# A two-layer trunk whose implicit-filter network runs on both halves of the partitions

**Profile.** One profiled execution on the slowest core, in us unless ns is written; L12 is line 12 of the kernel. 1 busy time (PEld: TensorE's weight loads), 2 busy tenths in 40 slices (PEclk: granted clock), 3 DMA queues, 4 the chain that ended last, 5 costly groups with the idle time before them and its releaser, 6 DMA issues.

```text
span 1439.1 us, 17876 instructions
## 1 busy us (share of the span) xinstructions
PE 1289.8 (90%) x6608; PEld 754.8 (52%) x6608; DVE 656.8 (46%) x1369; ACT 354.2 (25%) x835; POOL 273.8 (19%) x291
## 2 busy tenths in 40 slices
PE   5899999999997898898999999999999789997872
PEld 1445656666645554444444565566664555554441
DVE  4646538597535221433144463769953522221112
ACT  1411121556511111111221111245650111111111
POOL 0200310000100442332230022000010044332232
PEclk8999999999997899999999999999999889999997
DMA  8814222446475889999971251343037589999984
GB/s 284 322 46 146 88 106 88 177 175 188 182 285 198 315 321 376 410 406 404 386 284 47 100 193 58 136 176 117 1 114 293 203 325 391 399 401 402 401 329 145
DMA packets 100837, 338.85 MB, mean 235 GB/s; under 512 B 30085, under 2 KB 34821, under 8 KB 75499
## 3 DMA queue, kind: packets, MB, share of 16 engines
q1 hardware_dynamic: 75208, 307.55, 54.9%
q0 software_dynamic: 15072, 16.85, 5.2%
q10 hardware_dynamic: 10468, 13.28, 2.6%
HBM read 326.16 MB, written 29.00 MB: 247 GB/s over the span
## 4 chain that ended last, share of the span: by engine, by line
PE 79%; DVE 9%; ACT 4%; issue 4%; DMA 2%; POOL 1%; SPq 0%; ACTq 0%; POOLq 0%; DVEq 0%
PE bank L520 72%; PE bank L805 2%; PE bank L916 2%; DVE pr_r L2207 2%; ACT pr_r L1545 2%; DVE pr_r L2210 1%; PE bank L641 1%; DMA big<-in_ada_w_dram 1%; POOL small L1625 1%; DVE small L2056 1%; DVE big L1785 1%; DMA x_tok<-x_rows 0%; DVE part L1946 0%; ACT ht_r L1471 0%; DVE ht_r L2051 0%
## 5 line engine op out<-in xcount | busy, mean ns | idle before, releaser
L520 PE MATMUL bank<-big,pr_r 128*64 128x256 f32 (+2 forms) x3032 | 425.1, 400 | 43.5 <-DVE pr_r L2210 22.6
L520 PEld LDWEIGHTS bank<-big,pr_r 128*64 128x64 f32 (+1 forms) x3032 | 254.6, 152 | 183.6 <-issue 95.2
L520 PE MATMUL bank<-big,ht_r 128*128 128x512 f32 (+3 forms) x832 | 315.4, 557 | 3.3 <-ACT ht_r L1498 2.2
L520 PEld LDWEIGHTS bank<-big,ht_r 128*128 128x128 f32 (+1 forms) x832 | 147.6, 190 | 133.6 <-issue 119.2
L520 PE MATMUL bank<-big 128*128 128x256 f32 (+4 forms) x496 | 163.0, 466 | 8.7 <-ACT big L1345 3.6
L1700 POOL DMA_INDIRECT x_rows<-ht_r,slot_i x64 | 102.1, 1595 | 321.8 <-DVE ht_r L2213 306.9
L2207 DVE TENSOR_TENSOR pr_r<-pr_r,bank 64x256 f32<-64x256 f32 x65 | 27.5, 423 | 218.9 <-ACT pr_r L1545 213.9
L1545 ACT ACTIVATE pr_r<-bank 64x256 f32<-64x256 f32 x64 | 24.1, 377 | 404.1 <-PE bank L520 404.1
L520 PEld LDWEIGHTS bank<-big 128*128 128x128 f32 (+2 forms) x496 | 89.8, 192 | 47.8 <-issue 25.0
L2213 DVE SCALAR_TENSOR_TENSOR ht_r<-bank,mix_r,mod 128x512 f32<-128x512 f32 x65 | 48.8, 751 | 132.6 <-PE bank L520 132.6
L520 PE MATMUL bank<-ht_r,big 128*128 128x512 f32 x192 | 84.8, 604 | 1.4 <-ACT ht_r L1372 1.4
(11 more groups left out here) (308 smaller groups left out, 1250.3 us busy)
## 6 DMA issues: line engine op xcount, KB each, us to landing
big<-in_moe_w_gate_dram SPq DMA_DIRECT2D x59, 1024.0 KB, 17.9
big<-in_moe_w_up_dram SPq DMA_DIRECT2D x59, 1024.0 KB, 22.5
big<-in_moe_w_down_dram SPq DMA_DIRECT2D x59, 1024.0 KB, 25.3
big<-in_ada_w_dram SPq DMA_DIRECT2D x16, 3072.0 KB, 11.5
big<-in_w_in_dram SPq DMA_DIRECT2D x4, 3072.0 KB, 14.1
big<-in_w_out_dram SPq DMA_DIRECT2D x4, 2048.0 KB, 8.6
mod<-in_ada_b_dram SPq DMA_DIRECT2D x12, 512.0 KB, 9.9
x_tok<-in_moe_w_gate_dram SPq DMA_DIRECT2D x6, 1024.0 KB, 15.8
```

The lines of the kernel that those rows point to most:

```text
L520: return nc.tensor.matmul(o, l, r, start=start, stop=stop)
```

**Old kernel.**

| what | value |
|---|---|
| median of 3 runs | 1445.69 us (1445.01 to 1451.64) |
| the profiled execution's own time | 1440.89 us |
| span of its trace | 1439.1 us |
| TensorE busy, share of the span | 1289.8 us, 90% |
| VectorE / ScalarE / GpSimd busy | 656.8 / 354.2 / 273.8 us |
| mean granted TensorE clock | 0.963 of full speed |
| HBM read | 326.16 MB |

**Reference program.**

```python
c_act = silu(c)
for l in range(2):
    mod = (c_act @ ada_w[l] + ada_b[l])            # 1024 -> 6144, used as six vectors of 1024
    h = rms_norm(x, ln1_g[l]) * (1 + sc1) + sh1
    cols = h @ w_in[l]
    ...                                            # three attention groups
    y_d = hyena_mixer(cols_d, ...)                 # convolves with the filters below
    x = x + g1 * (mix @ w_out[l])
    x = x + g2 * hier_moe(rms_norm(x, ln2_g[l]) * (1 + sc2) + sh2)

# the filters of one layer: 512 positions, 33 features each, width 64
h = sin(freq[0] * (z @ w1 + b1))                   # 512x33 @ 33x64
h = sin(freq[1] * (h @ w2 + b2))                   # 512x64 @ 64x64
h = sin(freq[2] * (h @ w3 + b3))
filt = (h @ w4) * window                           # 512x64 @ 64x1024, four tiles of 128 positions
```

**Modification.** The 512 positions are split in two halves of 256: the first half's network runs on partitions 0 to 63, the second's on 64 to 127. Weights, biases and frequencies of the network, and `w4`, are loaded twice, once for each half. In layer 0 the second half's small loads are issued on ScalarE's queue, ahead of its first activation; `w4`'s second copy is issued on SyncE's queue between the first copy and the window. Each layer's product becomes two of 256 columns; the VectorE and ScalarE operations work on 128 x 256 in place of 64 x 512. In TensorE's program order of layer 0, the third layer comes before chunk 0's product, and filter tiles 0, 1 and 2 before chunk 1's; chunk 0's sum moves behind tiles 0 and 1, and its `mod_take` behind VectorE's work on them. ScalarE's third sine moves ahead of its copy of chunk 0's parts. In layer 1 the same loads are all on SyncE's queue.

```diff
+        def load_network(q, l, half):
+            for w, name, n in ((hw1, "hy_w1", 33), (hw2, "hy_w2", 64), (hw3, "hy_w3", 64)):
+                q.dma_start(w[upper(half, n), :], of_layer(name, l)).then_inc(net_in, 16)
...
+        def load_positions(q, half):
+            q.dma_start(zT[upper(half, 33), :], a["k_z"][:, half * (S // 2):(half + 1) * (S // 2)]).then_inc(z_in, 16)
+        def network_product(nc, b, j, half):
+            n = 64 if j else 33
+            return nc.tensor.matmul(b[upper(half, 64), 0:S // 2], (hw1, hw2, hw3)[j][upper(half, n), :],
+                                    (mlp_h if j else zT)[upper(half, n), :], start=True, stop=True)
...
                     network(1)
                     pe.wait_ge(rep_ready, 1)
-                    mod_parts_sum("ada", 0)
                     pe.wait_ge(mlp_ready, 2)
                     network(2)
+                    mod_parts_sum("ada", 0)
+                    pe.wait_ge(mlp_ready, 3)
+                    pe.wait_ge(hy_in, 16 * 3)
+                    filter_rows(0)
+                    filter_rows(1)
                     pe.wait_ge(ones_set, 1)
                     mod_sum(0)
-                    pe.wait_ge(mlp_ready, 3)
-                    pe.wait_ge(hy_in, 16 * 2)
-                    filter_rows(0)
-                    filter_rows(1)
+                    filter_rows(2)
                     mod_parts_sum("ada", 1)
                     b = A.bank("fp")
-                    filter_rows(2)
                     filter_sums(b, 0)
...
             def load_filters(l):
-                sp.dma_start(w4, of_layer("hy_w4", l)).then_inc(hy_in, 16)
+                for half in range(2):
+                    sp.dma_start(w4[upper(half, 64), :], of_layer("hy_w4", l)).then_inc(hy_in, 16)
                 sp.dma_start(window, a["k_window"].rearrange("(t p) c -> p t c", p=P)).then_inc(hy_in, 16)
...
+            load_network(act, 0, 1)
+            load_positions(act, 1)
             act.wait_ge(c_in, 16)
             A_(c_act, c_sb, ACT.Silu).then_inc(c_ready, 1)
...
                     sine(0)
                     sine(1)
+                    sine(2)
                     part_evac("ada", 0)
-                    sine(2)
...
-                        took(TS(mlp_y, b[0:64, :], hb[:, j:j + 1], hf[:, j:j + 1], ALU.add, ALU.mult))
+                        took(TS(mlp_y, b[:, 0:S // 2], hb[:, j:j + 1], hf[:, j:j + 1], ALU.add, ALU.mult))
                         reduce_angle(step, mlp_y, mlp_k).then_inc(sin_in, 1)
-                    v.wait_ge(mod_in, 16 * 4)
-                    mod_take(0)
                     for t in range(NT):
+                        if t == 2:
+                            v.wait_ge(mod_in, 16 * 4)
+                            mod_take(0)
```

More of the change, by code:

```diff
@@ L172, in trunk @@
         mixT = at(ht_r, 0, 6, S)
-        window, w4, zT = ar(12288, NT, CH), ar(13312, D, rows=64), ar(14336, S, rows=33)
+        window, w4, zT = ar(12288, NT, CH), ar(13312, D), ar(14336, S // 2)
         bias_b, s_b = ar(14848, S), ar(15360, S)
-        mlp_y, mlp_k, mlp_h = (ar(15872 + 512 * j, S, rows=64) for j in range(3))
+        mlp_y, mlp_k, mlp_h = (ar(15872 + 512 * j, S // 2) for j in range(3))
         f_even, f_odd = ar(15872, S), ar(16384, S)
@@ L236, in trunk @@
         c_act, c_full = sm(KT), sm(KT)
-        hw1, hw2, hw3 = sm(64, 33), sm(64, 64), sm(64, 64)
-        hb, hf = sm(3, 64), sm(3, 64)
+        hw1, hw2, hw3 = sm(64), sm(64), sm(64)
+        hb, hf = sm(3), sm(3)
         conv_w, conv_b = sm(18), sm(6)
@@ L511, in row_of @@
             return a[name][bass.ds(l, 1)]
+        upper = lambda half, n: slice(64 * half, 64 * half + n)
+        def load_network(q, l, half):
+            for w, name, n in ((hw1, "hy_w1", 33), (hw2, "hy_w2", 64), (hw3, "hy_w3", 64)):
+                q.dma_start(w[upper(half, n), :], of_layer(name, l)).then_inc(net_in, 16)
+            for j, name in enumerate(("hy_b1", "hy_b2", "hy_b3")):
+                q.dma_start(hb[upper(half, 64), j:j + 1], row_of(name, l).rearrange("a n -> n a")).then_inc(net_in, 16)
+            q.dma_start(hf[upper(half, 64), :], of_layer("hy_sin_freq", l).rearrange("j n -> n j")).then_inc(net_in, 16)
+        def load_positions(q, half):
[4 more added lines that the diff above has]
+                                    (mlp_h if j else zT)[upper(half, n), :], start=True, stop=True)
         ctx.enter_context(nc.allow_non_contiguous_dma(reason="vectors of a few KB with one element on a partition"))
@@ L550, in network @@
                     def network(j):
-                        mm(V.bank(f"f{j}")[0:64, :], (hw1, hw2, hw3)[j], mlp_h if j else zT).then_inc(ready_v, 1)
+                        b = V.bank(f"f{j}")
+                        network_product(nc, b, j, 0)
+                        network_product(nc, b, j, 1).then_inc(ready_v, 1)
                     def filter_rows(t):
@@ L556, in filter_rows @@
                             b = V.bank(f"h{t}{d}")
-                            mm(b[:, :], mlp_h[:, t * P:(t + 1) * P], w4[:, d * S:(d + 1) * S]).then_inc(ready_v, 1)
+                            r = upper(t // 2, 64)
+                            mm(b[:, :], mlp_h[r, t % 2 * P:(t % 2 + 1) * P], w4[r, d * S:(d + 1) * S]).then_inc(ready_v, 1)
                     def filter_sums(b, t):
@@ L563, in filter_sums @@
                         last.then_inc(ready_a if t == NT - 1 else sq_used, 1)
-                    pe.wait_ge(net_in, 16 * 7)
-                    pe.wait_ge(z_in, 16)
+                    pe.wait_ge(net_in, 16 * 14)
+                    pe.wait_ge(z_in, 32)
                     network(0)
@@ L964, in next_filter @@
                         else:
-                            pe.wait_ge(net_in, 16 * 7 * (l + 2))
-                            pe.wait_ge(z_in, 16 * (l + 2))
-                        return mm(b[0:64, :], (hw1, hw2, hw3)[j], mlp_h if j else zT)
+                            pe.wait_ge(net_in, 16 * 14 * (l + 2))
+                            pe.wait_ge(z_in, 32 * (l + 2))
+                        network_product(nc, b, j, 0)
+                        return network_product(nc, b, j, 1)
                     if what == "row":
@@ L970, in next_filter @@
                         pe.wait_ge(mlp_ready, 3 * (l + 1) + 3)
-                        pe.wait_ge(hy_in, 16 * 2 * (l + 2))
-                        return mm(b[:, :], mlp_h[:, t * P:(t + 1) * P], w4[:, d * S:(d + 1) * S])
+                        pe.wait_ge(hy_in, 16 * 3 * (l + 2))
+                        r = upper(t // 2, 64)
+                        return mm(b[:, :], mlp_h[r, t % 2 * P:(t % 2 + 1) * P], w4[r, d * S:(d + 1) * S])
                     if what == "square":
@@ L1114, in _ @@
             sp.dma_start(c_sb, a["c"].rearrange("b (p k) -> p (b k)", k=KT)).then_inc(c_in, 16)
-            load_network(0)
-            load_positions()
+            load_network(sp, 0, 0)
+            load_positions(sp, 0)
             load_chunk(("ada", 0), 0)
@@ L1141, in layer @@
                     if c == OUT[0] and l + 1 < DEPTH:
-                        load_network(l + 1)
+                        for half in range(2):
+                            load_network(sp, l + 1, half)
                         load_conv(l + 1)
@@ L1239, in layer @@
                     if e == 11 and l + 1 < DEPTH:
-                        load_positions()
+                        for half in range(2):
+                            load_positions(sp, half)
                         load_filters(l + 1)
@@ L2218, in next_filter @@
                         j = which[0]
-                        TS(mlp_y, b[0:64, :], hb[:, j:j + 1], hf[:, j:j + 1], ALU.add, ALU.mult).then_inc(job_taken_v, 1)
+                        TS(mlp_y, b[:, 0:S // 2], hb[:, j:j + 1], hf[:, j:j + 1], ALU.add, ALU.mult).then_inc(job_taken_v, 1)
                         if j == 0:
```

**Effect.** The kernel needs nearly the same time, 0.40% more.

| | before | after the change |
|---|---|---|
| median of 15 runs each | 1445.84 us (1442.74 to 1451.64) | 1452.38 us (1446.41 to 1457.38) |
| ratio to before, 95% interval | | 1.0040 [1.0026, 1.0055] |
| the profiled execution's own time / span | 1440.89 / 1439.1 us | 1456.62 / 1454.6 us |
| mean granted TensorE clock of the profiled execution | 0.963 | 0.958 |
| TensorE / VectorE busy | 1289.8 / 656.8 us | 1295.3 / 647.7 us |

The kernel became 0.40% slower, about 6 us; predicted were 2 us less. VectorE did lose 9 us of work. The two spans differ by 15.5 us, far more than the medians: the profile of before caught an execution faster than all 15 timed ones, and the profile of after one slower than most.

The account below looks back on a forecast made before the run. The start was taken as bound by the three layers' alternation to about 28 us, then TensorE at half clock; 1.3 us left, the sum's 1.56 us and a possible kept clock were weighed to a 2 us gain: 1443.5 us, range 1438.5 to 1448.5.

Parts of the forecast that it names:

- third sine ends 5 us earlier: Layer 0's filter network: the third sine would end about 5 us earlier, near 23 us.
- VectorE's reduction falls from 2.12 to about 1.4 us: Filter network: the angle's three reduction steps on 128x256; with four other operations and the sine, 2 us saved per layer.
- The tiles wait for the window: Start of layer 0: window landing put off 0.75 us by w4's second copy; tiles near 26.9 us, not 28.23.
- Chunk 0's sum takes this back: Layer 0, behind the filter tiles: the 1.56 us sum, formerly in a gap, takes back the 1.3 us left.
- the shorter gap lets TensorE keep its clock: Ahead of layer 0's filter tiles: a shorter gap might keep the clock, halving the eight passes of 7.06 us.
- the hoped-for mechanism: Layer 0's filter tiles: a shorter gap keeps TensorE's clock, so the passes of 7.06 us take half.
- VectorE's work on the tiles and chunk 1's landing cap the gain: Layer 0, at the filter tiles: these two limit what the kept clock gives to 3 to 4 us.
- The extra copies in layer 1 cost at most 1 us: Layer 1's network, behind experts' products: the extra copies cost at most 1 us.
- the strongest other case: Half clock stays, chunk 0's sum takes 3 us behind the tiles, doubled loads hold experts up 1 us: 1448 us.
- its other side: The strongest way to a slower result: half clock, a 3 us sum and doubled loads costing 1 us, giving 1448 us.

**Why the prediction was wrong.**

The forecast was 1443.5 us, a gain of 2 us, out of a filter network whose third sine ends 5 us earlier; measured was a loss of 0.40% [0.26%, 0.55%], 1452.38 us against 1445.84.

**The main cause** has two parts, of about equal size by the medians. First, the doubled loads: put alone into the kernel before, with nothing reading the copies, they cost 0.25% [0.12%, 0.38%] (1452.15 against 1448.12 us), and the changed kernel with the program orders of before still costs 0.19% [0.03%, 0.35%]. So no gain from the faster network itself was resolved beside its loads. Secondly, the new program orders together with the faster network: they bring TensorE to the filter tiles well before the window has landed. With those orders put back, 0.40% falls to 0.19%; with the window's load moved ahead of 2 MB of other vectors instead, it falls from 0.43% [0.26%, 0.61%] to 0.21% [0.09%, 0.34%]. Either way about 3 us come back; in each of these two comparisons the intervals still overlap a little, and the argument rests on two different edits that agree. The orders alone, in the kernel before, are a gain of 0.20% [0.05%, 0.35%].

Step by step:

- *VectorE's reduction falls from 2.12 to about 1.4 us, about 2 us saved per layer of the network, third sine 5 us earlier, near 23 us.* Right: 1.34 us, and the sine ended at 22.0 us.
- *The tiles wait for the window, landing near 26.9 us, so 1.3 us of the 5 are left.* The wait was right, the time too early: the tiles started at 27.68 us in one trace of the change, at 28.33 in another, and at 28.03 with ten tiny products put at the head of TensorE's program, against 28.23 us before. Almost nothing was left of the 5 us. The forecast counted the bytes of the second copy of `w4`, but put nothing for its issue on SyncE's queue. With two copies to issue, the window's own issue began at 10.65, 11.38 and 11.01 us in these traces, against 9.79 before; this delay and the 0.75 us for the bytes, added to the landing at 26.1 us, give 27.7, 28.4 and 28.1 us, an estimate that meets the three starts to about 0.1 us.
- *Chunk 0's sum takes this back, unless the shorter gap lets TensorE keep its clock; weighed to a gain of 2 us.* This is one of the two steps that failed. The gap ahead of the tiles did not get shorter: it was 3.58 us before, ended by the third sine, and 3.81, 4.88 and 6.08 us in the three traces of the changed program, where it follows chunk 0's product and is ended by the window. The clock stayed at half through the tiles (7.16 us) and now through the sum too (2.84, 2.93 and 2.72 us where it had taken 1.56). The products with `w_in` then began at 72.23, 76.81 and 72.76 us, against 71.88 in the changed kernel with the orders of before and 70.40 with the window moved ahead. (The 71.70 of the kernel before is that of its fast execution; its other variants with the old orders have 72.23 to 73.05.) That the hoped-for mechanism exists is shown by the orders alone: there the gap was 0.68 us, the clock 1.00, the tiles took 3.70 us. The Trainium skill, "TensorE: Matmul & The Clock Gate", Part 1, describes TensorE as fast only while it is kept busy, with half the clock after it idled; these traces agree, with 0.56 and 0.60 for the stretch behind the gaps of 3.58 and 3.81 us and 1.00 behind that of 0.68 us.
- *VectorE's work on the tiles and chunk 1's landing cap the gain.* Chunk 1's part was right, and the cap lower than said; that VectorE's work caps it no run shows. With the window moved ahead the tiles ran from 23.43 us without a gap at full clock, and TensorE then waited 5.07 us for chunk 1, which came at 35.6 us; the products with `w_in` began 1.3 us earlier than before. Behind the window the next limit is a load again.
- *The extra copies in layer 1 cost at most 1 us; all doubled loads 1 us in the strongest other case.* This is the other step that failed, by its size: all doubled loads cost 3.6 us (1.7 to 5.5). About 1.4 us of it is seen among layer 0's experts, where the copies for layer 1 pass between the experts' weights: from the 12th to the last expert every trace with them took 176.4 to 177.4 us, every trace without 175.3 to 175.6. The rate over 28 us there fell from 369 to 355 GB/s with the DMA engines full in both, which gives an estimate of 1.9 us. Where the rest lies was not located. The Trainium skill, "DMA: Bandwidth & Descriptors", Rules for kernel authors, says that two transfers to the two halves of the partitions serialize on the same 16 engines; these traces agree in so far as the engines were as busy without the copies (1.04) as with them, and the copies put other loads off.

The prediction named the right waits, and its other side had half clock, slow sum and doubled loads together, though only at 1448 us. It held the gain for likelier without working out the gap: chunk 0's product ahead of the tiles ended at 23.87 us in the trace after, so even with tiles at 26.9 us TensorE would have idled for 3.0 us, not far from the 3.58 us that had left it at half clock before. What a wait of 3.0 us ahead of the tiles does no run shows.

**What the pair of traces suggested and the runs refuted.** The two spans differ by 15.5 us, and the largest jumps, 4 to 4.6 us in each layer, lie where TensorE's results for the fourth expert reach ScalarE 2.2 us late. That shows in all ten other traces, among them kernels as fast as before or faster (with the products split alone, 0.15% faster, it was 2.30 us), and is missing only in the profiled execution of before, which at 1440.89 us was faster than each of its 15 timed runs. So it needs no part of the change. The kernel before has only this one trace, so how often it shows there is not known; what makes it is open.

**What stays open.** Part of the loss goes with TensorE's clock: in the 15 runs of the change, those at a mean granted clock of 0.963 and 0.965 took 1446.4 and 1446.5 us, and those at 0.955 to 0.958 took 1453 to 1457 us; the changed kernel's runs had 0.960 on average, those of before 0.963. One such stretch lies in the first products with `w_in`, between 68 and 81 us: half clock in four of five traces with the new orders, which makes these products 1.4 to 3.0 us longer than the 41.47 us of the others, in none of six with the old ones. The second trace of the same changed kernel had none there, but it is that of the fastest of its six runs, so this stretch may well be a part of what the change costs. By the first expert of layer 0 the changed program stood at 485.20, 485.38 and 479.67 us, against 478.77 with the orders of before and 478.95 with the window moved. Which wait sets the stretch off was not found, and whether the clock carries the loss or only follows the waits is not shown.

**What to carry to other kernels.**

Before a stage is made faster, look at what it will wait for next, and compare landing times of loads with the new start, not the durations of the work: here the filters' window and then chunk 1 took all of a 5 us gain. Count the issue of an added load too, not only its bytes: it puts off every load behind it in the queue. A reordering that closes a gap under one schedule can open it under another, so measure orders and data layout apart. In a stretch where the DMA engines are full, a copy of a small load can cost more than its bytes (here 1.4 us for 0.30 MB, which are 0.8 us at 369 GB/s), and two single traces may differ by more than the change is worth: set the profiled execution's own time beside the timed runs first.

**What the runs showed of the hardware.**

- A completion of TensorE's reached ScalarE 2.16 to 2.37 us after the products' recorded end at one fixed place in each layer, in ten traces of eleven, and 0.04 us after it in one.
- After a wait of 1.98 us ahead of the tiles TensorE ran them at the full clock (3.70 us); after waits of 3.58, 3.81, 4.33, 4.88, 5.07 and 6.08 us the work that followed was seen at half clock, at least at first.
- Executions of one kernel on a single core differed by 11 us (1446.41 to 1457.38 us), and the shorter ones had the higher mean granted clock (0.955 to 0.965; a correlation of -0.8 over the 15 runs).
- With the DMA engines equally full (1.04), the rate over 28 us was 369 GB/s without the copies and 355 with them, the copies' own bytes included; the same stretch of the other traces had 366 to 368 without and 346 to 361 with them.
- SyncE took 0.83 us to issue one copy of `w4` and 1.58, 1.87 and 2.35 us to issue two in three traces of the changed program; the issue of the load behind them began 0.86 to 1.59 us later than before.
